# Recurrence input scale from one Tanh, input norm applied by GpSimd one step behind, gate weights in a raw slot of their own

### What does this kernel compute?

```python
h = layer_norm(x, ln_in_g, ln_in_b)
z = x @ w_in + b_in                                  # -> q, k, v, xl, gl
xl = causal_dwconv(xl, lconv_w, lconv_b)             # width 4
r = sigmoid(xl @ w_a + b_a)                          # 8 blocks of 64 x 64
i = sigmoid(xl @ w_x + b_x)
log_a = -LRU_C * r * softplus(-lam)
a = exp(log_a)
mult = sqrt(-expm1(2.0 * log_a))
u = mult * (i * x)                                   # x is the convolved xl
h_t = a_t * h_(t-1) + u_t                            # the scan
y_lru = h * gelu(gl)
...
# chunked band attention, output projection, layer norm, gated FFN, layer norm
```

### What was edited?

- The scale of the recurrence's input was made from two activations, Exp (2 log a) and Tanh (-log a), and one DVE operation, and later multiplied by the input. Now Tanh of half the exponent, t = tanh(-log a / 2), is written to `state`, and DVE multiplies the input by (1 + a). One Exp per unit is gone. Since (1 - a)/(1 + a) = t, the later root of t, times (1 + a) and the input, is the same value.
- DVE's first product signals a new semaphore `gate_in`, which frees the gate banks and the `xc` buffer; its second operation waits for the first.
- From the seventh input tile on, POOL applies the norm itself (`z_pool`) with a `tensor_scalar` of 128x1024, right behind its coefficients. ACT did it one unit later.
- In the first block PE makes the xl product of a unit before the gates of the unit two before it, and ACT, DVE and POOL follow suit. From the second block on the gates of a unit are always made two units later.
- The fourth raw weight is not a fourth turn of the three slots: it has a place of its own, the free ring memory, and is loaded earlier than the input tiles of the second block. The low part of the gate weights is made by POOL.
- The last block's four scans are spread over the projection list, and `res 0` and some groups are moved.

```diff
@@ -81,7 +81,7 @@
 FFN_SLOTS = 11
 HID = 3
 
-POOL_JOBS = {JOB_V[1], JOB_V[3], JOB_OUT + 5, JOB_OUT + 7}
+POOL_JOBS = {JOB_GATES, JOB_V[1], JOB_V[3], JOB_OUT + 5, JOB_OUT + 7}
 
 
 GROUPS = []
...
@@ -94,11 +94,11 @@
 SPLIT_GROUPS = [sum(k != "g" for k, _, _ in GROUPS[:g]) for g in range(len(GROUPS) + 1)]
 
 
-PROJECT = [("gate", 18), ("w", 6), ("chunk", 0), ("group", 0), ("group", 1), ("w", 7), ("gate", 19),
-           ("chunk", 1), ("group", 2), ("group", 3), ("w", 8), ("root", 4), ("u", 16), ("u", 17), ("u", 18), ("u", 19),
-           ("scan", 16), ("scan", 17), ("scan", 18), ("scan", 19), ("zero", 0),
-           ("chunk", 2), ("group", 4), ("w", 9), ("group", 5), ("chunk", 3), ("w", 10), ("group", 6),
-           ("res", 0), ("chunk", 4), ("w", 11), ("group", 7), ("chunk", 5), ("w", 12), ("group", 8),
+PROJECT = [("gate", 18), ("w", 6), ("chunk", 0), ("w", 7), ("gate", 19), ("root", 4), ("group", 0), ("group", 1),
+           ("u", 16), ("u", 17), ("u", 18), ("u", 19), ("zero", 0), ("scan", 16),
+           ("chunk", 1), ("w", 8), ("group", 2), ("group", 3), ("scan", 17), ("scan", 18),
+           ("chunk", 2), ("w", 9), ("group", 4), ("group", 5), ("chunk", 3), ("w", 10), ("scan", 19), ("group", 6),
+           ("chunk", 4), ("w", 11), ("group", 7), ("chunk", 5), ("w", 12), ("group", 8), ("res", 0),
            ("chunk", 6), ("w", 13), ("group", 9), ("y_lru", 0), ("chunk", 7), ("w", 14), ("group", 10),
            ("chunk", 8), ("w", 15), ("group", 11), ("chunk", 9), ("w", 16), ("group", 12),
            ("chunk", 10), ("group", 13), ("w", 17), ("w", 18), ("q_halo", 0), ("chunk", 11), ("group", 14), ("w", 19),
...
@@ -217,6 +217,7 @@
     xc_lo = m.at(R_LRU + 32768, "xc_lo", [2, 512], F32R)
     z = m.at(R_Z, "z", [7, ZP])
     raw = m.at(R_RAW, "raw", [RAW_SLOTS, D])
+    raw_first = m.at(R_RING, "raw_first", [D])
     ring_hi = [m.at(R_RING + 8192 * s, f"ring_hi{s}", [KD, P], F32R) for s in range(2)]
     ring_lo = [m.at(R_RING + 8192 * s + 4096, f"ring_lo{s}", [KD, P], F32R) for s in range(2)]
     h_part = m.at(R_RING + 8192, "h_part", [2, 512])
...
@@ -369,6 +370,13 @@
 
         return SCALE if j in JOB_CHUNK and CHUNKS[JOB_CHUNK.index(j)][0] == "q" else 1.0
 
+    def raw_slot(j):
+
+        return j if j <= RAW_SLOTS else (j - 1) % RAW_SLOTS
+
+    def raw_at(j):
+        return raw_first[:, :] if j == RAW_SLOTS else raw[:, raw_slot(j), :]
+
     def wait_low(eng, j):
 
         if j in POOL_JOBS:
...
@@ -384,7 +392,7 @@
                 eng.wait_ge(proj_done, GROUP_END[i - 2])
             if i == 1:
                 eng.wait_ge(h_lo_done, (NBLK - PLAIN) * KD)
-                eng.wait_ge(recur_ready, UNITS - 2)
+                eng.wait_ge(gate_in, UNITS - 2)
         elif j in JOB_V:
             eng.wait_ge(y_lru_done, NA)
         elif JOB_OUT <= j < JOB_OUT + 4:
...
@@ -433,10 +441,14 @@
         else:
             eng.wait_ge(h_part_done, i - KD * PLAIN + 1)
 
+    FRONT_TILES = len(TILE_OF_BLOCK[0]) + len(TILE_OF_BLOCK[1])
+
     def wait_norm(eng, n):
 
         if n == 1:
             eng.wait_ge(z1_ready, 1)
+        elif n >= FRONT_TILES:
+            eng.wait_ge(z_pool, n - FRONT_TILES + 1)
         else:
             eng.wait_ge(z_ready, n if n else 1)
 
...
@@ -448,16 +460,17 @@
             return (tiles[0:2], tiles[2:3], tiles[3:4], [])[c]
         return [HALO_TILE] if s == NA * (NBLK - 2) else []
 
+    def norm_at(s):
+
+        b, c = divmod(s, NA)
+        if b + 2 < NBLK:
+            return list(TILE_OF_BLOCK[b + 2])[c:c + 1]
+        return norm_tiles(s)
+
     def recur_units(s, first):
 
         b, c = divmod(s - first, NA)
         return [NA * b + 2 * c, NA * b + 2 * c + 1] if b >= 0 and c < 2 else []
-
-    def gate_units(s):
-
-        if s < 6 or s % NA not in (2, 3):
-            return [s - 2] if s >= 2 else []
-        return [s - 3, s - 2] if s % NA == 3 else []
 
     NORM_ORDER = [t for b in range(2) for t in TILE_OF_BLOCK[b]] + [
         t for s in range(UNITS) for t in norm_tiles(s)]
...
@@ -492,20 +505,18 @@
                 sp.dma_start(z_slot(t)[0:rows(t), :], src).then_inc(x_in[slot], 16)
 
             def load_job(j):
-                if j >= RAW_SLOTS:
-                    wait_low(sp, j - RAW_SLOTS)
-                sp.dma_start(raw[:, j % RAW_SLOTS, :], io["weights"][j]).then_inc(raw_in[j % RAW_SLOTS], 16)
+                if j > RAW_SLOTS:
+                    wait_low(sp, j - RAW_SLOTS - int(j <= 2 * RAW_SLOTS))
+                sp.dma_start(raw_at(j), io["weights"][j]).then_inc(raw_in[raw_slot(j)], 16)
 
             sp.dma_start(cols[:, :], io["cols"]).then_inc(consts_in, 16)
             for t in TILE_OF_BLOCK[0]:
                 load_x(t)
             load_job(0)
             sp.dma_start(ident[:, :], io["ident"]).then_inc(ident_in, 16)
-            load_job(1)
-            load_x(TILE_OF_BLOCK[1][0])
-            load_job(2)
-            load_job(3)
-            for t in TILE_OF_BLOCK[1][1:]:
+            for j in range(1, JOB_GATES):
+                load_job(j)
+            for t in TILE_OF_BLOCK[1]:
                 load_x(t)
             load_job(4)
             for t in TILE_OF_BLOCK[2][:2]:
...
@@ -583,11 +594,16 @@
                 own.wait()
                 g.tensor_scalar(z_shift[0:r, i, :], mean_var[0:r, i, 0:1], rstd[0:r, i, :], -1.0,
                                 ALU.mult, ALU.mult).then_inc(z_coef, 1)
+                if n >= FRONT_TILES:
+                    a = z_slot(t)[0:r, :]
+                    pool.wait_ge(z_coef, n + 1)
+                    g.tensor_scalar(a, a, rstd[0:r, i, :], z_shift[0:r, i, :], ALU.mult, ALU.add
+                                    ).then_inc(z_pool, 1)
 
             def weights_lo(j):
                 hi, lo = job_place(j)
                 pool.wait_ge(w_hi_done, j + 1)
-                g.tensor_tensor(out=lo, in0=raw[:, j % RAW_SLOTS, :], in1=f32(hi), op=ALU.subtract
+                g.tensor_tensor(out=lo, in0=raw_at(j), in1=f32(hi), op=ALU.subtract
                                 ).then_inc(w_lo_pool, 1)
 
             def h_low(b, k):
...
@@ -632,6 +648,7 @@
                 b, c = divmod(s, NA)
                 n = BLOCKS[b][1]
                 pool.wait_ge(root_done, b + 1)
+                pool.wait_ge(recur_ready, s + 1)
                 g.tensor_tensor(out=state[:, c, 0:n], in0=state[:, c, 0:n], in1=inflow[:, c, 0:n],
                                 op=ALU.mult).then_inc(u_done, 1)
 
...
@@ -639,23 +656,21 @@
             for n in range(N0):
                 norm_of(n)
             done_norm = N0 + len(TILE_OF_BLOCK[1])
-            norm_of(N0)
-            for k in range(KD):
-                h_low(0, k)
-            for n in range(N0 + 1, done_norm):
+            weights_lo(JOB_GATES)
+            for n in range(N0, done_norm):
                 norm_of(n)
             for s in range(UNITS):
                 for b, k in turn_blocks(s):
                     h_low(b, k)
                 xl_head(s)
-                for _ in norm_tiles(s):
+                if s < NA:
+                    xc_low(s)
+                for _ in norm_at(s):
                     norm_of(done_norm)
                     done_norm += 1
-                now = recur_units(s, 5)
-                for i in now[:1]:
-                    input_u(i)
-                xc_low(s)
-                for i in now[1:]:
+                if s >= NA:
+                    xc_low(s)
+                for i in recur_units(s, 5):
                     input_u(i)
 
             for stage, i in PROJECT:
...
@@ -772,9 +787,9 @@
 
             def weights_hi(j):
                 hi, _ = job_place(j)
-                act.wait_ge(raw_in[j % RAW_SLOTS], 16 * (j // RAW_SLOTS + 1))
+                act.wait_ge(raw_in[raw_slot(j)], 16 * sum(raw_slot(i) == raw_slot(j) for i in range(j + 1)))
                 wait_place(act, j)
-                nc.scalar.activation(hi, raw[:, j % RAW_SLOTS, :], ACT.Copy, scale=weight_scale(j)
+                nc.scalar.activation(hi, raw_at(j), ACT.Copy, scale=weight_scale(j)
                                      ).then_inc(w_hi_done, 1)
 
             def h_high(b, k):
...
@@ -806,7 +821,7 @@
 
                 if s >= 3:
                     act.wait_ge(xc_lo_done, s - 2)
-                    act.wait_ge(recur_ready, s - 2)
+                    act.wait_ge(gate_in, s - 2)
                 nc.scalar.activation(xc[s % 3][:, 0:n], bank(2 + s % 2)[:, 0:n], ACT.Identity,
                                      scale=col("taps", NA * (CW - 1) + c), bias=conv0[:, late, c:c + 1]
                                      ).then_inc(xc_in, 1)
...
@@ -826,12 +841,11 @@
                     act.wait_ge(scan_done, NA * (b - 1) + c + 1)
                 rt = lambda row: rate[:, row, c:c + 1]
                 nc.scalar.activation(decay[:, c, 0:n], r, ACT.Exp, scale=rt(0), bias=rt(0))
-                nc.scalar.activation(state[:, c, 0:n], r, ACT.Exp, scale=rt(1), bias=rt(1))
```

(105 more changed lines are left out.)

### Where does the old version spend its time?

The page is one execution under the profiler, slowest core; times in us unless marked ns, Lnnn a source line. Parts: engine busy times, 40 slices in busy tenths (PEclk is TensorE's granted clock), DMA queues, the critical chain, the costliest instruction groups (busy, mean ns, idle before and its releaser), DMA issues.

```text
span 601.0 us, 8637 instructions; the slowest of 8 cores (597.6 to 601.0 us)
## 1 busy us (share of the span) xinstructions
PE 526.7 (88%) x3183; PEld 478.1 (80%) x3183; DVE 428.2 (71%) x689; ACT 329.2 (55%) x512; POOL 208.9 (35%) x312
## 2 busy tenths in 40 slices
PE   1755999796999969999988989969999999999990
PEld 1654988696878959988878978769999999999980
DVE  4965899987767485851267645669888888888847
ACT  2748899988477645611266652137555445544510
POOL 1331448946453080342154531013121332233202
PEclk9777999999899989999989999979999999999996
DMA  7813062000001414412012055075665655555301
GB/s 214 249 70 90 17 184 97 2 0 1 1 2 35 138 65 154 128 61 81 9 46 89 8 141 174 1 217 177 206 211 185 204 176 180 179 202 176 106 0 70
DMA packets 18512, 65.30 MB, mean 109 GB/s; under 512 B 2195, under 2 KB 2595, under 8 KB 18470
## 3 DMA queue, kind: packets, MB, share of 16 engines
q1 hardware_dynamic: 18470, 64.75, 33.9%
HBM read 63.69 MB, written 1.05 MB: 108 GB/s over the span
## 4 chain that ended last, share of the span: by engine, by line
PE 65%; DVE 13%; ACT 11%; issue 4%; POOL 4%; DMA 1%; DVEq 0%; POOLq 0%; SPq 0%; ACTq 0%
PE pair L194 15%; PE pair L195 15%; PE pair L196 15%; PE pair L1638 10%; PE pair L1591 5%; DVE xc L1063 2%; PE pair L1534 2%; ACT hT_hi L786 1%; DMA z<-in_x 1%; POOL state L635 1%; PE pair L1544 1%; DVE stats L1015 1%; DVE stats L1016 1%; ACT state L838 1%; ACT z L847 1%
## 5 line engine op out<-in xcount | busy, mean ns | idle before, releaser
L194 PE MATMUL pair<-h1T_hi,ffn_hi 128*128 128x258 f32 x352 | 101.1, 287 | 0.5 <-DVE h1T_lo L1307 0.5
L195 PE MATMUL pair<-h1T_lo,ffn_hi 128*128 128x258 f32 x352 | 100.5, 285 | 0.0
L196 PE MATMUL pair<-h1T_hi,ffn_lo 128*128 128x258 f32 x352 | 100.4, 285 | 0.0
L760 POOL TENSOR_SCALAR up<-up,cols 128x2 f32<-128x2 f32 x44 | 47.1, 1071 | 139.4 <-ACT up L984 139.4
L777 ACT ACTIVATE ffn_hi<-raw 128x1024 fp32r<-128x1024 f32 x66 | 69.5, 1056 | 46.3 <-PE pair L1638 34.5
L1008 DVE TENSOR_TENSOR ffn_lo<-raw,ffn_hi 128x1024 fp32r<-128x1024 f32 x66 | 80.4, 1220 | 14.6 <-ACT ffn_hi L777 14.5
L194 PEld LDWEIGHTS pair<-h1T_hi,ffn_hi 128*128 128x128 f32 x352 | 67.7, 192 | 1.4 <-DVE h1T_lo L1307 0.6
L195 PEld LDWEIGHTS pair<-h1T_lo,ffn_hi 128*128 128x128 f32 x352 | 68.0, 193 | 0.9
L196 PEld LDWEIGHTS pair<-h1T_hi,ffn_lo 128*128 128x128 f32 x352 | 67.6, 192 | 0.0
L194 PE MATMUL pair<-hT_hi,wxl_hi 128*128 128x384 f32 (+2 forms) x160 | 58.6, 366 | 4.0 <-DVE hT_lo L1044 4.0
L195 PE MATMUL pair<-hT_lo,wxl_hi 128*128 128x384 f32 (+2 forms) x160 | 57.8, 361 | 0.0
(11 more groups left out here) (216 smaller groups left out, 1389.6 us busy)
## 6 DMA issues: line engine op xcount, KB each, us to landing
raw<-in_weights SPq DMA_DIRECT2D x95, 512.0 KB, 3.7
z<-in_x SPq DMA_DIRECT2D x16, 512.0 KB, 8.4
gain<-in_ln_g SPq DMA_DIRECT2D x2, 512.0 KB, 7.2
shift<-in_ln_b SPq DMA_DIRECT2D x2, 512.0 KB, 7.9
gain<-in_ln_in_g SPq DMA_DIRECT2D x1, 512.0 KB, 10.8
shift<-in_ln_in_b SPq DMA_DIRECT2D x1, 512.0 KB, 12.6
b_out<-in_b_out SPq DMA_DIRECT2D x1, 512.0 KB, 4.0
near_a<-in_near SPq DMA_DIRECT2D x1, 512.0 KB, 4.4
```

The source lines that it names most:

```text
L194: pe.matmul(out, w_hi, x_hi, start=start, stop=False)
L195: pe.matmul(out, w_hi, x_lo, start=False, stop=False)
L196: return pe.matmul(out, w_lo, x_hi, start=False, stop=stop)
L760: g.tensor_scalar(edge, edge, col("keep", CORES - 1), 1.0, ALU.mult, ALU.mult).then_inc(up_ready, 1)
```

### How long did it take before?

| | |
|---|---|
| time, median of 3 runs | 610.76 us (602.71 to 611.40) |
| profiled execution, its own time | 602.8 us |
| its span on the slowest core (core 1) | 601.0 us; the eight cores 597.6 to 601.0 us |
| busy over the span | PE 526.7 us (88%), DVE 428.2 (71%), ACT 329.2 (55%), POOL 208.9 (35%) |
| chain that ended last | PE 65%, DVE 13%, ACT 11%, issue 4%, POOL 4% |
| mean granted TensorE clock | 0.951 on core 1 |

### What happened to the run time?

Slower: a run takes 3.0% more time than it did.

The changed kernel took 621.27 us (median, 620.95 to 621.83). Against the kernel before, run beside it, the ratio is 1.0297, with a 95% interval of 1.0256 to 1.0338, so it is about 18 us slower. The profiled execution has a span of 619.4 us, against 601.0 us. Slow runs, with cores at a lowered clock, are left out of the ratios (of the kernel before, 602.5 and 602.7 us count here), and in the last two experiments, where no run was free of such cores, only the cores with a mean clock of at least 0.94 are compared.

The account below looks back on a forecast made before the run. PE's idle time from 20 to 240 us was taken as the bound, with ACT mostly holding the waits from 60 to 140 us. Gains of 5, 2, 4 and 3 us less 3 gave 11 us off 602.7, about 592 us, range 584 to 602.

Parts of the forecast that it names:

- the xl product put ahead of the first gates: From 20 to 60 us: the xl product fills the first gates' 5.4 us wait for xc_lo; 5 us counted as gain.
- the weights: In the same first stretch: earlier weights and the gate weights' low part moved to POOL give 2 us more.
- the stretch from 60 to 140 us: Here ACT is as full as PE and mostly holds the chain of waits; 4 of PE's 5.7 us idle return.
- spread scans and earlier gates: Behind 140 us: 3 of PE's 11.2 us idle return, with gates no longer waiting for DVE's second operation.
- POOL's later `xc_lo`: In the recurrent branch: POOL's added tiles can make xc_lo 2 us later now and then; a cost of 3 us.
- PE's idle 33.7 us: From 20 to 240 us: PE's whole idle time, the most better order can return, apart from the clock.
- The count of tiles: Norm moved from ACT to POOL: ten full tiles, 12.6 us off ACT and 21 us onto POOL.
- POOL has 50.7 of 80 us busy, so it holds them: From 60 to 140 us: POOL has room for the ten added norm tiles, 21 us in all.
- The price of a tile on POOL: POOL's norm of 1024 columns: about 2.1 us a tile, scaled from 926 ns at a mean of 448 columns.
- the strongest other way of the prediction: Each of ten tiles delays xc_lo and gates 2.1 us, only 5 us returns: about 619 us; slower by over 2%: 0.05.

Follow-up runs that it names:

- the last two experiments: ScalarE applying the norm again, on the kernel with all three edits: 605.9 us; the kernel before with only the recurrence's input scale changed: 594.3 us; kernel before 599.5 us.

### Why was the prediction wrong?

The main cause of the measured 18 us is the new place of a few items in the engines' in-order lists. In the changed kernel, with ScalarE's old gate order put back the ratio to the kernel before fell from 1.030 to 1.016, with the first block's DVE and POOL lists put back to 1.020, with the norm of the last block's fourth tile made on POOL one unit earlier to 1.026, and with all three to 0.997 (600.8 us), 19.6 us less, with all of POOL's added work still on POOL. The prediction said 592 us, faster, and took these moves for harmless or didn't price them.

- **The failed step: the sum counted new orders as gains only.** It gave 5 us for the xl product put ahead of the first gates, 2 for the weights, 4 for the stretch from 60 to 140 us and 3 for spread scans and earlier gates, and set against them 3 us for POOL's later `xc_lo`. What a moved item holds up behind it in its list stood at nothing. It took PE's idle 33.7 us from 20 to 240 us as the most that a better order could return, and gave no thought to how much a worse one could add. From 20 us up to the last unit of the recurrent branch PE's idle time went from 28.6 to 48.5 us, and the same matmuls took 5.2 us more at a clock of 0.87 in place of 0.91.
- **"3 come back by the spread scans and by gates that no longer wait for the second DVE operation".** The term left out that ACT's gates moved to the third unit of a block, ahead of the evacuation of xl. There the Exp waited for scans, 13.0 us in five waits. With the gates back at their old place alone, 8.3 us came back, the largest single part.
- **The first wait moved and a longer one came.** The prediction counted 5 us for the gates' wait for `xc_lo`, 5.4 us, that was to be filled by the xl product. That product waited 5.6 us itself, for its bank, and the first gates started only 0.4 us earlier, though with one more product done; the first four units came 1.0 to 7.1 us earlier. In the same lines DVE's low parts went behind the convolution, and POOL's norm came to stand between one `xc_lo` and the next head of xl (the small operations with which POOL opens a unit ahead of DVE's convolution). PE stood for 10.2 us, and the fifth unit was 4.4 us late. With these two lists put back it came 7.9 us earlier and the kernel was 5.7 us faster.
- **One tile too late.** The count of tiles was taken as ten, and it is eleven; which one is last was not asked. The last tile of the last block came right before its reader, and PE stood for 12.0 us, where its longest such wait had been 4.0 us. Moved alone one unit earlier, it returned about 2.5 us and left 8.2 us of the wait; with all three edits 6.9 us were left. What holds these isn't settled.
- **"POOL has 50.7 of 80 us busy, so it holds them".** In the total it did: with eleven tiles on POOL and the three edits made the kernel took 600.8 us beside 602.5 us. The reason given doesn't carry it, though. A busy share says nothing of a list worked through in order; what counts is the sum of the steps between one head of xl and the next, 5.9 us a unit in the first block. With the three edits the stretch from the fifth unit to the thirteenth still took 69.1 us, with 61.8 us before the change, and 9.3 us won behind the recurrent branch hide that. How much of it is POOL's norm isn't known.
- **The price of a tile on POOL was too high, not too low.** 2.1 us was worked out from 926 ns at 448 columns; it measured 1.43 us. So the strongest other way of the prediction, 619 us, hit the time by luck: it let each of ten tiles hold up `xc_lo` by 2.1 us, and with all the tiles on POOL the time fell to 600.8 us by other edits.
- **ACT's relief was real, but not where it was counted.** One activation less a unit, with nothing else changed, made the undisturbed cores 5.2 us faster (594.3 against 599.5 us). The prediction counted 4 us for the stretch from 60 to 140 us, since ACT was as full as PE there. From the fifth unit to the thirteenth, which fills most of that stretch, this run took 61.4 us in place of 61.8 us.

The description of the change said that POOL applies the norm from the seventh tile on; it is the sixth.

The Trainium skill states, in "PSUM — Partial Sum Buffer", section "Engine vs sequencer instructions", that "ScalarE/VectorE/GpSimdE queues are strict FIFO". The trace agrees: ACT's evacuation of xl, which needed no scan, started at 119.57 us behind an Exp that had waited for a scan until 118.23 us, though its product had been there since 115.6 us.

### What carries over to other kernels?

When a change moves work to an idle engine, add up the steps between two turns of the loop in that engine's list; its busy share doesn't tell. For every item moved in an in-order list, ask what its wait will hold up behind it, and for every producer which copy is the last one that the next stage needs. When a change bundles a saving with new orders, put the saving on alone first: here it was worth about 5 us, and the new places of a few items cost about 20. And when a total comes out level, compare it stage by stage: here a branch 6 us slower and a stretch behind it 9 us faster made up 600.8 us.

### What was not expected of the hardware?

DVE's cast of 128x512 to `xc_hi` took 427 ns in the mean of eight before the change and 871 ns after it. In the changed kernel it took 1.31 to 1.32 us in the four units of the third block, where POOL was normalising a tile, and 0.43 us in the last block, where it wasn't. The smaller cast of 128x384 took 1.25 to 1.26 us in two units of the second block, where it fell on such an operation, and 0.36 us in the other two. POOL's and DVE's timelines in unit 9:

```profile
111.92 1.63 POOL L600 TENSOR_SCALAR z<-z,rstd,z_shift 128x1024 f32<-128x1024 f32 x1
...
112.51 1.32 DVE L1087 CAST xc_hi<-xc 128x512 fp32r<-128x512 f32 x1
```

The cast ends 0.28 us behind POOL's operation. With the norm on ScalarE all eight took 428 ns in the mean again. It isn't special to the norm: in the kernel with the Tanh alone one cast on core 0 took 1.13 us, and ended 0.29 us behind a multiplication of POOL (100.88 us, 1.57 us) that had started 0.73 us before it. The Trainium skill has this in "SBUF — State Buffer", section "Who interferes with whom": DVE's copies and casts can take a pair of ports that it shares with GpSimd, and whoever issues second is blocked until the first is done. The trace agrees, with 1.32 us in place of 0.43 us. It is some 0.9 us a unit in six of the 20 units. The kernel with the three edits had it in six units too and was as fast in all as the kernel before; what it costs there wasn't tried.
